# Evacuations of the key units placed between the decays of a recurrent unit, and a gate product placed one unit later

## The diff under test

On ScalarE the evacuations of key units 0, 1 and 2 move from behind the rounding of chunk fv1 to places between and behind the two decays; key units 3 to 7 move ahead of the wait for the fourth recurrent tile, where they were before spread over the roundings and the square behind it. On TensorE the gate products of tile 1 come one gD1 unit later, and those of tile 2 one fq1 unit later (behind unit 7 rather than unit 6).

```diff
@@ tensor_lru
         if i == 1:
             pe.wait_ge(a.gla.y_ready.sem, a.gla.y_ready.at(a.gla.GROUPS))
             lru.gates_pe(pe, 0)
+        if i == 2:
             lru.gates_pe(pe, 1)
     for t in range(TT):
         k.project(pe, L, "fq1", t)
-        if t == 6:
-            lru.gates_pe(pe, 2)
+    lru.gates_pe(pe, 2)
     for t in range(TT):
         k.project(pe, L, "fk1", t)
         if t == 0:
@@ scalar_lru
     lru.gates_act(act, 2)
     lru.gates_act(act, 3)
     lru.decay_act(act, link, 2)
+    fox.evac(act, "fk", 0)
+    fox.evac(act, "fk", 1)
     lru.decay_act(act, link, 3)
+    fox.evac(act, "fk", 2)
     lru.root_act(act, 2)
     lru.root_act(act, 3)
@@ scalar_fox
     k.round_chunk(act, L, "fv1")
-    for t in range(3):
+    for t in range(3, TT):
         half.evac(act, "fk", t)
     act.wait_ge(a.lru.done.sem, a.lru.done.at(CT))
     a.outD.round(act, 0)
-    half.evac(act, "fk", 3)
     a.outD.round(act, 1)
-    half.evac(act, "fk", 4)
     half.square_act(act, 0)
-    half.evac(act, "fk", 5)
-    half.evac(act, "fk", 6)
-    half.evac(act, "fk", 7)
     k.round_chunk(act, L, "outD0")
```

## What the kernel has to compute

```python
h = rms_norm(x, norm_g)
proj = h @ w_in                                  # gates, inputs of four mixers; b_q, b_k, b_v feed fox, d_x the recurrence
...
xc = conv(xb, conv_w) + conv_b                   # width 4, causal, per channel
r = sigmoid(xg @ w_r + b_r); i = sigmoid(xg @ w_i + b_i)      # block-diagonal gates
log_a = -LRU_C * r * softplus(-lam); a = exp(log_a)
bx = sqrt(-expm1(2.0 * log_a)) * (i * xc)
h_t = a_t * h_(t-1) + bx_t                       # associative scan over 1024 positions
...
qh = rms_norm(split_heads(q, 64), g_q); kh = rms_norm(split_heads(k, 64), g_k)
```

## Baseline

| what | before |
|---|---|
| time, median of 3 runs | 2557.62 us (2554.61 to 2559.73) |
| the profiled execution's own time | 2563.05 us |
| its span | 2561.1 us |
| TensorE busy | 2378.4 us, 93% |
| ScalarE busy | 916.2 us, 36% |
| VectorE busy | 1152.7 us, 45% |
| granted TensorE clock, mean | 0.972 |
| TensorE idle until a key unit is evacuated (L240 after fox_k L1156), both layers | 13.5 us, 4 waits, longest 5.5 us |
| start of one product of a key unit to the start of the next, at full clock | 0.96 us (2.88 us for a unit of three) |
| ScalarE idle until the first outD chunk lands, first layer | 4.91 us |

### Profiler output for the unedited kernel

The page is one execution under the profiler, slowest core; times in us unless marked ns, Lnnn a source line. Parts: engine busy times, 40 slices in busy tenths (PEclk is TensorE's granted clock), DMA queues, the critical chain, the costliest instruction groups (busy, mean ns, idle before and its releaser), DMA issues.

```text
span 2561.1 us, 35840 instructions
## 1 busy us (share of the span) xinstructions
PE 2378.4 (93%) x14804; PEld 1818.1 (71%) x14804; DVE 1152.7 (45%) x1756; ACT 916.2 (36%) x1508; POOL 843.2 (33%) x920
## 2 busy tenths in 40 slices
PE   7988999898999999899999889989999999998998
PEld 7767877885695786555697778788756858765556
DVE  4277144624325216565433862254342441266542
ACT  4322225513324333344432323263143343334341
POOL 1264221312513520354323532222134154204452
PEclk9999999998999999999999999999999999999999
DMA  4100331230100112200311003404101002131003
GB/s 145 53 18 1 99 116 38 99 115 1 34 17 1 48 54 92 81 1 1 133 67 53 18 7 94 153 1 151 64 1 34 17 1 64 38 115 58 1 1 123
DMA packets 91875, 141.34 MB, mean 55 GB/s; under 512 B 18209, under 2 KB 65345, under 8 KB 91713
## 3 DMA queue, kind: packets, MB, share of 16 engines
q1 hardware_dynamic: 91712, 139.05, 15.8%
HBM read 105.48 MB, written 33.55 MB: 54 GB/s over the span
## 4 chain that ended last, share of the span: by engine, by line
PE 77%; DVE 15%; ACT 4%; issue 2%; POOL 1%; DMA 1%; SPq 0%; POOLq 0%; DVEq 0%; ACTq 0%
PE psum L240 31%; PE psum L494 12%; PE psum L1382 6%; PE psum L1367 4%; PE psum L1336 4%; DVE gla_A L753 3%; PE psum L1368 3%; PE psum L1370 3%; PE psum L1349 2%; PE psum L1321 2%; PE psum L732 2%; PE psum L1389 1%; PE psum L984 1%; PE psum L1769 1%; DVE mla_nm L1517 1%
## 5 line engine op out<-in xcount | busy, mean ns | idle before, releaser
L198 POOL TENSOR_TENSOR w_lo<-w_raw,w_hi 128x512 fp32r<-128x512 f32 (+3 forms) x240 | 328.0, 1399 | 958.6 <-ACT w_hi L189 958.6
L240 PE MATMUL psum<-w_hi,h_hi 128*128 128x256 f32 (+3 forms) x1280 | 188.5, 291 | 18.8 <-ACT fox_k L1156 13.5
L240 PE MATMUL psum<-h_hi,w_hi 128*128 128x512 f32 x768 | 203.6, 408 | 0.0
L1580 POOL TENSOR_TENSOR mla_acc<-mla_acc,mla_p 128x512 f32<-128x512 f32 (+3 forms) x160 | 162.3, 1028 | 109.5 <-ACT mla_p L1450 108.2
L240 PE MATMUL psum<-h_lo,w_hi 128*128 128x512 f32 x768 | 197.6, 400 | 0.0
L240 PE MATMUL psum<-h_hi,w_lo 128*128 128x512 f32 x768 | 192.0, 392 | 0.0
L240 PEld LDWEIGHTS psum<-w_hi,h_hi 128*128 128x128 f32 x1280 | 169.4, 196 | 26.4 <-ACT fox_k L1156 14.3
L240 PE MATMUL psum<-w_lo,h_hi 128*128 128x256 f32 (+3 forms) x1280 | 182.2, 286 | 5.7 <-POOL w_lo L198 5.7
L240 PE MATMUL psum<-w_hi,h_lo 128*128 128x256 f32 (+3 forms) x1280 | 181.9, 285 | 0.0
L189 ACT ACTIVATE w_hi<-w_raw 128x2048 fp32r<-128x2048 f32 (+3 forms) x60 | 113.4, 1894 | 188.3 <-PE psum L494 173.3
L1580 POOL TENSOR_TENSOR fox_acc<-fox_acc,fox_p 128x512 f32<-128x512 f32 (+3 forms) x160 | 148.8, 950 | 92.6 <-ACT fox_p L1450 91.8
(11 more groups left out here) (318 smaller groups left out, 4556.1 us busy)
## 6 DMA issues: line engine op xcount, KB each, us to landing
w_raw<-in_w_in_dram SPq DMA_DIRECT2D x38, 1024.0 KB, 5.5
out_dram<-x_rows SPq DMA_DIRECT2D x64, 512.0 KB, 2.6
x_rows<-out_dram SPq DMA_DIRECT2D x56, 512.0 KB, 5.3
w_raw<-in_w_out_dram SPq DMA_DIRECT2D x16, 1024.0 KB, 6.5
x_first<-in_x_dram SPq DMA_DIRECT2D x8, 512.0 KB, 7.4
x_rows<-in_x_dram SPq DMA_DIRECT2D x8, 512.0 KB, 5.6
w_raw<-in_w_in_dram SPq DMA_DIRECT2D x2, 1088.0 KB, 8.8
w_raw<-in_w_in_dram SPq DMA_DIRECT2D x2, 1056.0 KB, 8.0
```

What stands on the lines that cost most here:

```text
L198: last = pool.tensor_tensor(self.w_lo[c["set"]][:, at], self.w_raw[c["set"]][:, at], self.w_hi[c["set"]][:, at].bitcast(F32), ALU.subtract)
L240: last = pe.matmul(o, lhs, rhs, start=(kk == 0 and n == 0), stop=(kk == KT - 1 and n == 2))
L1580: pool.tensor_tensor(acc, acc, p, ALU.add).then_inc(self.acc_done.sem, 1)
```

## A guess before measuring

The prediction took the end of the recurrence, then load, rounding and fifth value unit, to set the time. Recurrence terms net about nothing; half clock adds 2 x 1.8, about 3.5 us: 2561 us, 8 in 10 between 2555.5 and 2565.5.

## On the chip

Run time went up by 0.71%.

The changed kernel took 2577.43 us (median of 4 runs, 2572.73 to 2584.57), the kernel before 2558.68 us in the same comparison (4 runs, 2554.61 to 2560.66): a ratio of 1.0071 with a 95% interval of 1.005 to 1.0091, so 13 to 23 us slower. Both say slower, by 18.7 us in the first and 12.6 us in the second.

What follows compares the result with a forecast made beforehand.

Steps and rivals of the forecast that it cites:

- the recurrence was to end as early as before: ScalarE and VectorE chain ahead of the outD load: end about unchanged, last gate product at 465.6 us.
- two terms: In the recurrence: 0.94 us gained at tile 2's gate product, 0.91 us paid for three evacuations; net about nothing.
- The fifth value unit: On TensorE, waiting for its bank behind ScalarE's rounding: claimed to start at 485.2 us, give or take 0.7.
- the half clock: On TensorE behind the new idle time at the fifth value unit: 1.5 to 2 us a layer slower, on the chain.
- the stall that the change removes: TensorE's 5.51 us wait for key unit 0, then some 2.6 us of half clock: claimed off the path setting the end.
- GpSimd's remainder: On TensorE, a new wait of some 2.3 us for the remainder of fv1, ready at 466.7 us.
- The rival in which the recurrence would end 2 to 3 us earlier: Earlier sigmoids, scans meeting less GpSimd splitting: about 2552 us; chance of faster by over 0.2% put at 0.16.
- the load of the first outD chunk: After the recurrence, ahead of rounding and the fifth value unit: taken to run from 471.4 to 479.8 us.

Runs made afterwards that it cites:

- the second: The changed kernel against the kernel before, timed again with the last of the follow-up runs: 2573.41 us beside 2560.85 us, ratio 1.005.

## Looking back

### Why the prediction was wrong

**The step that failed: the recurrence was to end as early as before.** The prediction took its end to depend on two terms, 0.94 us gained because the products of tile 2 would no longer wait for the convolution, and 0.91 us paid for three evacuations put ahead of the square roots, net nothing. It left out the third moved thing, at no price and without a reason: the gate products of tile 1 come one gD1 unit later (by 5.5 us). The scans of tiles 0 and 1 stand behind that product, the convolution of tile 2 stands behind the scans in VectorE's order, and the products of tile 2 stand behind the convolution. In the changed kernel the first pair's square roots come 26.8 us after the first gate product instead of 21.8, and TensorE's wait for the convolution grows from 0.94 to 3.02 us although its products had been moved one unit later. The two terms that the prediction did have are borne out: with tile 1's products put back where they were, the gate products of tile 3 start 1.2 us earlier than before (predicted 0.94), and from there to the end it is 29.0 us instead of 28.1, the 0.9 us of the evacuations. With tile 1's products late, those of tile 3 start 2.1 us later instead (50.5 us after the first gate product, 48.4 before). So the recurrence ended 2.9 us later in each layer (79.5 us instead of 76.5), and 4.7 us later (81.2) in another execution, where a group of gate products ran at half clock. The fifth value unit, forecast to start as before, give or take 0.7 us, started 4.2 us later counted from the first gate product: 2.9 by the recurrence and 1.3 by the load behind it.

**The slowdown has two causes of about the same size, and the late products of tile 1 are the one that the prediction left out.** Moved alone, in the kernel before, they made it 11.2 us slower (2571.19 us beside 2559.96). Put back in the changed kernel, they brought the recurrence back to 76.2 us and the time to 2567.21 us, from 2577.43 and 2573.41 in the two comparisons: 5.3 to 11.5 us of a loss of 12.6 to 18.7, each taken against the kernel before in its own comparison. The other cause is the moved evacuations, which alone made the kernel 9.6 us slower (2569.58 us): they delay the recurrence by 0.9 us a layer, go with a load 1.3 us longer, and put the half clock on the chain, 1.5 to 1.8 us in that profile. These add up to 7.7 us over both layers; the other 2 us are within the interval (7.2 to 13.3).

**Right: the stall that the change removes is not on the chain.** The prediction said that the 5.51 us at the key unit and the half clock behind it lie in slack. With the evacuations moved and nothing else the wait was gone and the kernel was slower, not faster; with tile 1's products late and nothing else the wait was still there, and the load and the value units behind it took what they took before. TensorE now waits 2.29 us for GpSimd's remainder (predicted 2.3) and 8.19 us at the fifth value unit (predicted 8 to 9; 9.66 us in another execution). These lengths come out partly by luck: counted from the first gate product, TensorE was ready for the fifth value unit some 4.5 us later than forecast, and the unit's bank came free 4.2 us later. The rival in which the recurrence would end 2 to 3 us earlier was not seen: its shortest time in any profile is 76.2 us, against 76.5 before.

**Half right: the half clock.** It was predicted at 1.8 us a layer behind the new idle time, at the fifth value unit. From there to the first outD product the trace shows 11.7 us growing to 14.2 in one execution and to 13.1 in another, and full clock when the idle time is filled with added products. Yet filling it lowered the kernel's time by only 0.7 us (2572.68 against 2573.41), so the term is shown in that stretch and not in the total.

**Missed: the load of the first outD chunk.** It was taken as 8.35 us, unchanged. It took 9.63 us, with the same bytes and the same order of loads. Over all profiles it took 9.5 to 9.7 us in the ten loads into which a 16 KB transfer of TensorE's instructions fell, and 8.3 to 8.5 us in the six without one. With the evacuations moved, TensorE is further on when the load starts, and the transfer falls inside, except in two layers with added products (8.40 and 8.51 us). That the transfer holds the load up stays unproven.

The sum: predicted +3.5 us, measured +13 to +19. By stretches it is 2 x (2.9 recurrence + 1.3 load + 2.5 half clock) = 13.4 us in the first profile. The remainder up to 18.7 us in the first comparison is within its interval (13 to 23 us) and is put down to nothing here.

### What to carry to other kernels

A diff with three moved things has three terms: price each one, the small line too, by asking which later instruction of which engine stands behind it in program order. The largest wait of the busiest engine is worth nothing when the chain passes it on another engine; look first for what the end of that wait would run into, here a load that starts only when a recurrence on ScalarE and VectorE is done. Work that only fills idle TensorE time early should not be bought with any delay at the head of such a recurrence. And compare a stage by lengths from event to event, in more than one execution: here the same stage of the same kernel took 112.4 us in one and 112.8 in another, but with 1.7 us more ahead of the load and 1.1 us less behind it.

### What the runs showed of the hardware that was not expected

The same idle time doesn't always bring the half clock. Behind the 3.0 us wait for the convolution the eight gate products took 3.7 us in both layers of one execution of the changed kernel, and 3.7 us in one layer and 5.4 us in the other of a second execution. Behind an idle time of 2.56 us left by the added products one layer came at half clock, and behind 2.08 us the other layer came at full clock. The Trainium skill, "TensorE: Matmul & The Clock Gate", Part 1, states that the number of products that run at half clock varies from run to run of the same kernel; these lengths agree. It may be one reason why a change of 13 us in the stage shows as 12.6 in one comparison and 18.7 in another, and why one profile of each kernel is not enough for terms of 2 us.

A load of 1 MB, queued behind four row transfers of 512 KB each, took 8.3 to 8.5 us six times and 9.5 to 9.7 us ten times, at the same place of the program, over eight versions of the kernel with two layers each. The ten have a 16 KB transfer of instructions inside and the six have none, so how far TensorE is in its own instructions when a load starts goes with when that load lands. The rate of all transfers over the load was the same both times, 398 and 399 GB/s in the kernel before and the changed one.
